# Last expert's first weights go to a third buffer and are asked for one matrix earlier

## The chip, the cores and the metric

One core of a Trainium2 chip runs the whole kernel; the other cores are idle. The metric is device time in microseconds (us), the median of the runs shown. Inputs and outputs are float32.

## The reference, cut to what matters

The model has a first block (a gated delta net and a retention mixer, each with a convolutional feed-forward) and a second block (a hyena and HGRN2 mixer, then a mixture of experts). The change touches the mixture alone: 512 tokens, 64 experts, two of them for each token.

```python
def expert_block(args):
    xe, e = args
    return (jax.nn.silu(xe @ w_gate[e]) * (xe @ w_up[e])) @ w_down[e]
...
h = h + hier_moe(rms_norm(h, norm_ffn[l]), w_router_group[l], w_router_expert[l],
                 w_gate[l], w_up[l], w_down[l])
...
h = rms_norm(h, norm_final)
```

`w_gate[e]` and `w_up[e]` are 1024 x 512, `w_down[e]` is 512 x 1024: 2 MB (2048 KB) each, 6 MB an expert, 384 MB in all, and each is read once.

## The kernel before, in words

All engines run stage by stage; the stages are written one after the other in each engine's program. Here the stage `Experts` and its end count. Each expert has 64 slots of tokens, so one pass over its weights does all its work; experts are taken in order 0 to 63, numbered e, with u = e mod 2.

**TensorE's order** (`tensor`, `step`). A step for expert e is: wait for e's gate and up weights; `project` (L4205 and L4206: up and gate, 32 matmuls in the trace, side by side in two halves of the array); `turn_act` (L4216) turns the activations of expert e - 1; `turn_x` (L4193) turns the tokens of expert e + 1; `down` (L4225) multiplies expert e - 1 with its down matrix. So the order at the end is: project 62, down 61, project 63, down 62, down 63, and each waits for all before it. The last step, for expert 63, has no `turn_x`, and its `project` is done in two halves of the rows: it starts when the first half of the weights is there and waits for the second half in the middle.

**Buffers.** There are two sets for gate and up weights and two for down matrices, used in turn, all in the arena. A third set for gate and up (`THIRD` = 2, in the room of `hT` and of the ring) is filled once, with the weights of expert 2, and not used again.

**SyncE's order** (`sync`). SyncE asks for all weights, on one queue (q1), and waits before each for its buffer to come free: gate and up of expert e when project e - 2 is done ("up" counts projections, with 2 added at the start), the down matrix of e when down e - 2 is done. A wait there holds back everything behind it. The end of its list, for the last experts:

```python
load_down(NE - 4, 0)          # L4173, down 60
load_up(NE - 2, 1)            # L4174, gate and up 62
load_down(NE - 3, 1)          # L4175, down 61
load_up_halves(NE - 1, 0)     # L4176, gate and up 63, four issues of 1 MB
for u in range(2):
    load_down(NE - 2 + u, u)  # L4178, down 62 and down 63
```

**After the last expert** come the scatter of its result (L4096, POOL), `FurtherBlocks` (its body is taken only if an expert has more than 64 tokens; no instruction of it is in the trace besides reading the count) and `Combine`: y rows are gathered (L4508), summed with the residual, normed and written out. Nothing of it starts before the last scatter has landed, apart from its turns of the residual on TensorE.

**Semaphores.** `Signals` counts by name; `SHARED` lets a name of one stage use a semaphore of an earlier stage, with the earlier count added to every wait.

Of the kernel before, what the change touches and what calls it, by code (L numbers as in the profile page):

```python
# [73 lines left out]
NE = N_GROUPS * PER_GROUP  # L74
# [93 lines left out]
class Steps:  # L168


    def __init__(self, eng, sem):
        self.eng, self.sem, self.n, self.shift = eng, sem, 0, 0
# [18 lines left out]
class Signals:  # L191
# [1 line left out]


    SHARED = {"heads_b": "heads_spread", "heads_e": "heads_eg", "heads_u": "heads_gram_q", "heads_v": "heads_gram", "heads_tok": "heads_system",
              "heads_A": "heads_queries", "heads_state": "heads_kb", "heads_scaled": "heads_vb", "norm_gated": "residual_shifted", "cond_in3": "residual_scaled"}

    def __init__(self, k, kind, **totals):
        self.k, self.kind = k, kind
# [361 lines left out]
class Setup:  # L561
# [20 lines left out]
    def sync(self, sp, cond):  # L582
        k = self.k
        sp.dma_start(k.ident[:], k.tables["t_ident"]).then_inc(k.sem("ident_in"), 16)
        self.first_loads = 1 + self.param_loads(sp, 0, "ident_in")
        cond.load_cond_w(sp)
        self.other_loads = sum(self.param_loads(sp, t, "params_in") for t in range(1, len(PARAM_TABLES)))
        sp.dma_start(self.x_in, k.ins["x"].rearrange("(t p) d -> p t d", p=P)).then_inc(k.sem("x_in"), 16)
# [794 lines left out]
class DeltaHeads(Signals):  # L1383
# [43 lines left out]
    def of(self, at, h):  # L1427
        return at[h // 2 % 2][h % 2]
# [2675 lines left out]
class Experts(Signals):  # L4104
# [4 lines left out]

    def __init__(self, k, m):  # L4110
        super().__init__(k, "moe", **{w: NE for w in ("x_turned", "x_copied", "act_turned")}, **{w: NE + 2 for w in ("up", "down", "silu", "acted")},
                         act_copied=NE + 1, y_copied=NE + 1, gate_in0=8 * NE, x_in0=8 * NE, y_out0=8 * NE, y_free=NE + 1)
        self.m = m

    def steps(self, eng, step):
# [11 lines left out]
    def sync(self, sp):  # L4127
        k, m = self.k, self.m
        for what in ("up", "down"):
            sp.sem_inc(self.sem(what), 2)  # L4130
        def load_w(e, u, what, freed, to, src, after=None):
            self.wait(sp, freed, e + 1 if after is None else after + 3)
            of = k.ins[src][bass.ds(e, 1)].rearrange("o (p k) n -> p (o k) n", p=P)
            sp.dma_start(to[u], of).then_inc(self.sem(f"{what}_in{u}"), 16)

        def load_up(e, u, after=None):
            load_w(e, u, "gate", "up", m.w_gate, "w_gate_2", after)
            load_w(e, u, "up", "up", m.w_up, "w_up_2", after)

        def load_up_apart(e):  # L4140
            of = lambda src: k.ins[src][e:e + 1].rearrange("o (p k) n -> p (o k) n", p=P)
            sp.wait_ge(k.sem("hn_turned"), TT)
            sp.dma_start(m.w_gate[self.THIRD], of("w_gate_2")).then_inc(k.sem("apart_in"), 16)
            for u in range(2):
                self.wait(sp, f"x_in{u}", 16)
            sp.dma_start(m.w_up[self.THIRD], of("w_up_2")).then_inc(k.sem("apart_in"), 16)

        def load_down(e, u):
            load_w(e, u, "down", "down", m.w_down, "w_down_2")

        def load_up_halves(e, u):
            self.wait(sp, "up", e + 1)
            for half in range(2):
                rows = slice(half * KD // 2, (half + 1) * KD // 2)
                for what, to, src in (("gate", m.w_gate, "w_gate_2"), ("up", m.w_up, "w_up_2")):
                    of = k.ins[src][e:e + 1].rearrange("o (p k) n -> p (o k) n", p=P)
                    sp.dma_start(to[u][:, rows], of[:, rows]).then_inc(k.sem("apart_in") if half else self.sem(f"{what}_in{u}"), 16)

        load_up(0, 0)
        load_up(1, 1)  # L4160
        load_down(0, 0)
        load_down(1, 1)
        load_up_apart(self.THIRD)
        load_up(3, 0, 0)
        load_down(2, 0)
        load_up(4, 1, 1)
        load_down(3, 1)
        load_up(5, 0)
        with sp.Fori(3, NE // 2 - 1) as i:
            for u in range(2):  # L4170
                load_down(i * 2 + u - 2, u)
                load_up(i * 2 + u, 1 - u)
        load_down(NE - 4, 0)  # L4173
        load_up(NE - 2, 1)  # L4174
        load_down(NE - 3, 1)  # L4175
        load_up_halves(NE - 1, 0)  # L4176
        for u in range(2):
            load_down(NE - 2 + u, u)  # L4178
        for u in range(2):
            self.wait(sp, f"y_out{u}", 16 * (NE // 2))  # L4180

    def tensor(self, pe):
        k, m = self.k, self.m
        pe.sem_inc(self.sem("silu"), 2)
        pe.sem_inc(self.sem("acted"), 2)
        pe.sem_inc(self.sem("act_copied"), 1)
        pe.sem_inc(self.sem("y_copied"), 1)
        upper, lower = slice(0, SLOTS), slice(SLOTS, 2 * SLOTS)


        def turn_x(u):
            for r in range(KD):
                ins = pe.transpose(k.ps[:, 0, r * SLOTS:(r + 1) * SLOTS], m.xe[u][:, r::KD], k.ident[0:SLOTS, 0:SLOTS])  # L4193
            ins.then_inc(self.sem("x_turned"), 1)

        def x_landed(i, u):
            self.wait(pe, f"x_in{u}", i * 16 + 16)

        def project(u, b, ahead, in_halves):
            for r in range(KD):  # L4200
                if r == KD - 1:
                    ahead()
                if r == KD // 2 and in_halves:
                    pe.wait_ge(k.sem("apart_in"), 64)
                pe.matmul(k.ps[upper, 2 + u, :], m.xeT[u][:, r, :], m.w_up[b][:, r, :], start=(r == 0), stop=(r == KD - 1))  # L4205
                ins = pe.matmul(k.ps[lower, 2 + u, :], m.xeT[u][:, r, :], m.w_gate[b][:, r, :], start=(r == 0), stop=(r == KD - 1))  # L4206
            ins.then_inc(self.sem("up"), 1)

        def act_ready(e):

            self.wait(pe, "acted", e + 2)
            self.wait(pe, "act_copied", e)

        def turn_act(u):
            for r in range(D_EXP // P):
                ins = pe.transpose(k.ps[:, 1, r * SLOTS:(r + 1) * SLOTS], m.act[u][:, r::D_EXP // P], k.ident[0:SLOTS, 0:SLOTS])  # L4216
            ins.then_inc(self.sem("act_turned"), 1)

        def down(e, u, i):
            self.wait(pe, f"down_in{u}", i * 16)  # L4220
            self.wait(pe, "act_copied", e + 1)
            self.wait(pe, "y_copied", e)
            for r in range(D_EXP // P):
                for h, half in enumerate(HALF_D):
                    ins = pe.matmul(k.ps[(upper, lower)[h], 6, :], m.actT[u][:, r, :], m.w_down[u][:, r, half], start=(r == 0), stop=(r == D_EXP // P - 1))  # L4225
            ins.then_inc(self.sem("down"), 1)

        def step(i, u, prev, next):
            e = i * 2 + u
            self.wait(pe, "x_copied", e + 1)  # L4230
            if isinstance(e, int) and e == self.THIRD:
                b = self.THIRD
                pe.wait_ge(k.sem("apart_in"), 32)
            elif isinstance(e, int) and e < self.THIRD:
                b = u
                self.wait(pe, f"gate_in{b}", 16)
                self.wait(pe, f"up_in{b}", 16)
            else:
                b = 1 - u
                self.wait(pe, f"gate_in{b}", i * 16 + 16 * u)  # L4240
                self.wait(pe, f"up_in{b}", i * 16 + 16 * u)
            self.wait(pe, "acted", e + 1)

            def ahead():
                if prev:
                    act_ready(e)
                if next:
                    x_landed(i + u, 1 - u)

            project(u, b, ahead, not next)  # L4250
            if prev:
                turn_act(1 - u)
            if next:
                turn_x(1 - u)
            if prev:
                down(e, 1 - u, i + u)

        x_landed(0, 0)
        turn_x(0)
        self.steps(pe, step)  # L4260
        act_ready(NE)
        turn_act(1)
        down(NE, 1, NE // 2)
# [497 lines left out]
```

## Time and profile before

| | |
|---|---|
| median of 3 runs | 3254.18 us (3249.32 to 3254.69) |
| profiled execution | 3252.95 us, span 3251.2 us |
| PE busy over the span | 2996.9 us (92%) |
| mean granted TensorE clock | 0.970 |
| share of the 16 DMA engines in slices 28 to 39 of 40 | 90% or more |
| rate there | 403 to 422 GB/s |

The span is from the first to the last instruction of the program. The stage of the experts fills about the last third of it, up to 3222 us; what follows is `Combine`.

### The profile page before, as it was taken

What the parts mean: (1) busy time and instruction counts of PE and PEld (TensorE: products, weight loads), DVE (VectorE), ACT (ScalarE), POOL (GpSimd) and SP (SyncE); (2) the same over time, 40 slices, a digit from 0 to 9 for tenths busy, and PEclk for the clock granted to TensorE, in tenths of its full rate; (3) what the DMA queues carried; (4) which work ended last, traced back from release to release, by engine and by line L of the source; (5) the groups of instructions that cost most, each with busy time, mean ns of one, the idle gap of its engine ahead of it and who ended that gap; (6) DMA issues with size and microseconds to landing.
All of it is one profiled execution on the core that took longest, in us unless ns stands there. A gap on an engine that the chain in (4) does not pass through costs nothing.

```text
span 3251.2 us, 39728 instructions
## 1 busy us (share of the span) xinstructions
PE 2996.9 (92%) x16024; PEld 2002.2 (62%) x16024; DVE 1128.2 (35%) x1839; ACT 774.4 (24%) x1100; POOL 898.6 (28%) x741
## 2 busy tenths in 40 slices
PE   7999999999999999999999899998888888888887
PEld 4777778878788667887879794454333333333333
DVE  4566585651610244224152675423111111111111
ACT  2435432232322233223143521111000000000001
POOL 2343534454353124444424240000111111111110
PEclk8999999999999999999999999998999989999999
DMA  7324355542223212223322121046999999999996
GB/s 256 91 79 141 120 182 171 192 131 75 85 90 104 65 35 82 91 90 110 84 60 80 39 84 55 1 168 245 408 411 422 415 406 408 410 413 404 406 406 256
DMA packets 255995, 631.54 MB, mean 194 GB/s; under 512 B 19217, under 2 KB 208690, under 8 KB 230525
## 3 DMA queue, kind: packets, MB, share of 16 engines
q1 hardware_dynamic: 245053, 619.23, 51.1%
q0 software_dynamic: 10240, 8.43, 0.8%
q8 instruction: 91, 1.49, 0.2%
q10 hardware_dynamic: 576, 2.10, 0.2%
q14 instruction: 35, 0.29, 0.0%
HBM read 633.88 MB, written 20.97 MB: 201 GB/s over the span
## 4 chain that ended last, share of the span: by engine, by line
PE 57%; DMA 20%; issue 7%; DVE 6%; PEld 5%; POOL 2%; ACT 2%; SPq 0%; PEldq 0%; DVEq 0%; POOLq 0%; ACTq 0%
DMA arena<-in_w_up 19%; PE ps L542 10%; PE ps L544 10%; PE ps L543 10%; PE ps L4205 8%; POOL ring_parts L425 2%; PEld ps L542 2%; PEld ps L544 2%; PE ps L3427 2%; PEld ps L543 2%; PE ps L3645 2%; PE ps L2482 1%; PE ps L2480 1%; PE ps L2481 1%; PE ps L2630 1%
## 5 line engine op out<-in xcount | busy, mean ns | idle before, releaser
L425 POOL TENSOR_TENSOR ring_parts<-ring,arena_parts 128x512 fp32r<-128x512 f32 x544 | 721.4, 1358 | 1028.4 <-ACT arena_parts L399 865.7
L542 PE MATMUL ps<-arena_parts,arena_parts 128*128 128x512 f32 (+1 forms) x2012 | 752.4, 374 | 16.7 <-POOL ring_parts L425 10.9
L544 PE MATMUL ps<-arena_parts,ring_parts 128*128 128x512 f32 (+1 forms) x2012 | 743.5, 370 | 0.0
L4205 PE MATMUL ps<-arena 128*64 128x512 f32 x1008 | 504.2, 659 | 152.1 <-DMA arena<-in_w_up 97.1
L543 PE MATMUL ps<-hT_parts,arena_parts 128*128 128x512 f32 (+1 forms) x1648 | 597.7, 363 | 0.0
L4206 PE MATMUL ps<-arena 128*64 128x512 f32 x1008 | 505.6, 660 | 0.0
L4205 PEld LDWEIGHTS ps<-arena 128*64 128x64 f32 x1008 | 146.8, 151 | 478.1 <-issue 475.9
L542 PEld LDWEIGHTS ps<-arena_parts,arena_parts 128*128 128x128 f32 x2012 | 380.5, 189 | 92.9 <-POOL ring_parts L425 14.3
L544 PEld LDWEIGHTS ps<-arena_parts,ring_parts 128*128 128x128 f32 x2012 | 380.6, 189 | 69.4
L399 ACT ACTIVATE arena_parts<-ring 128x2048 fp32r<-128x2048 f32 (+1 forms) x104 | 208.9, 2012 | 614.1 <-PE ps L544 570.4
L543 PEld LDWEIGHTS ps<-hT_parts,arena_parts 128*128 128x128 f32 x1648 | 311.0, 189 | 50.3 <-issue 0.2
L4295 DVE TENSOR_SCALAR arena<-ps 128x256 f32<-128x256 f32 x64 | 27.1, 424 | 838.7 <-PE ps L4216 838.7
L4096 POOL DMA_INDIRECT y_rows<-ring,y_of x64 | 64.7, 1011 | 839.6 <-ACT ring L4272 824.7
L4225 PE MATMUL ps<-arena 128*64 128x512 f32 x1024 | 233.8, 598 | 1.1 <-DMA arena<-in_w_down 1.1
L543 PE MATMUL ps<-arena_parts,arena_parts 128*128 128x512 f32 x544 | 216.4, 398 | 0.0
L4278 ACT ACTIVATE arena<-ps 64x512 f32<-64x512 f32 x64 | 38.0, 593 | 643.8 <-PE ps L4206 643.8
L4206 PEld LDWEIGHTS ps<-arena 128*64 128x64 f32 x1008 | 146.7, 151 | 0.0
L4225 PEld LDWEIGHTS ps<-arena 128*64 128x64 f32 x1024 | 68.2, 136 | 114.8 <-issue 109.3
L543 PEld LDWEIGHTS ps<-arena_parts,arena_parts 128*128 128x128 f32 x544 | 103.4, 190 | 25.0 <-issue 1.2
L4272 ACT ACTIVATE ring<-ps 128x512 f32<-128x512 f32 x64 | 38.2, 597 | 285.6 <-PE ps L4225 285.6
L2068 DVE SCALAR_TENSOR_TENSOR xT<-ps,mod,xT 128x512 f32<-128x512 f32 x28 | 21.0, 749 | 216.5 <-PE ps L544 216.4
L4091 POOL DMA_INDIRECT ring<-x_rows,x_of x64 | 61.5, 961 | 120.5 <-DVE y_of L4070 88.8
(615 smaller groups left out, 3623.7 us busy)
## 6 DMA issues: line engine op xcount, KB each, us to landing
arena<-in_w_down SPq DMA_DIRECT2D x64, 2048.0 KB, 23.1
arena<-in_w_gate SPq DMA_DIRECT2D x62, 2048.0 KB, 18.0
arena<-in_w_up SPq DMA_DIRECT2D x62, 2048.0 KB, 22.4
ring<-in_ffn_up SPq DMA_DIRECT2D x44, 1024.0 KB, 5.1
arena<-in_ada_w SPq DMA_DIRECT2D x14, 2048.0 KB, 9.9
ring<-in_ret_w_in SPq DMA_DIRECT2D x24, 1024.0 KB, 5.2
ring<-in_ffn_down SPq DMA_DIRECT2D x16, 1408.0 KB, 7.0
ring<-in_gdn_w_in SPq DMA_DIRECT2D x16, 1024.0 KB, 6.0
```

The lines of the kernel that those rows point to most:

```text
L399: act.activation(self.upper(room, n, kt, cols) if to is None else to, self.slot(n, kt, cols), ACT.Copy).then_inc(self.core.sem("chunk_roun ...
L425: ins = pool.tensor_tensor(lower[:, at], whole[:, at], upper[:, at], ALU.subtract)
L542: pe.matmul(out, upper[:, r], self.upper[r][:, part], start=(r == 0), stop=False)
L543: pe.matmul(out, upper[:, r], self.lower[r][:, part], start=False, stop=False)
L544: ins = pe.matmul(out, lower[:, r], self.upper[r][:, part], start=False, stop=(r == self.tiles - 1))
L3427: ins = pe.matmul(self.bank(j), w[:, r, j % 2 * P:(j % 2 + 1) * P], self.source(r), start=(first and r == rows[0]), stop=(last and r == ro ...
L3645: ins = pe.matmul(out(q), self.dft[:, q, t, at], of(q)[:, t, :], start=False, stop=(t == 1))
L4091: return pool.indirect_dma_start(m.xe[u], None, k.x_rows, at, bounds_check=T - 1, oob_is_err=False)
L4096: return pool.indirect_dma_start(k.y_rows, at, m.y_halves[u], None, bounds_check=2 * CHOICES - 1, oob_is_err=False)
L4205: pe.matmul(k.ps[upper, 2 + u, :], m.xeT[u][:, r, :], m.w_up[b][:, r, :], start=(r == 0), stop=(r == KD - 1))
L4206: ins = pe.matmul(k.ps[lower, 2 + u, :], m.xeT[u][:, r, :], m.w_gate[b][:, r, :], start=(r == 0), stop=(r == KD - 1))
L4225: ins = pe.matmul(k.ps[(upper, lower)[h], 6, :], m.actT[u][:, r, :], m.w_down[u][:, r, half], start=(r == 0), stop=(r == D_EXP // P - 1))
```

## The change

The gate and up weights of expert 63 go into the third set of buffers in place of set 0, and SyncE asks for them right behind those of expert 62, ahead of the down matrix of expert 61. Their wait is for projection 2, the last reader of the third set. The two halves get semaphores of their own, which share those of an earlier stage. TensorE's last step waits on these and reads the third set.

```diff
-              ... "cond_in3": "residual_scaled"}
+              ... "cond_in3": "residual_scaled", "moe_last_in0": "mixer_in_copied", "moe_last_in1": "ffn_convolved"}
...
+                         last_in0=32, last_in1=32, act_copied=NE + 1, ...
...
         def load_up_halves(e, u):
-            self.wait(sp, "up", e + 1)
+            self.wait(sp, "up", self.THIRD + 3)
...
-                    sp.dma_start(to[u][:, rows], of[:, rows]).then_inc(k.sem("apart_in") if half else self.sem(f"{what}_in{u}"), 16)
+                    sp.dma_start(to[self.THIRD][:, rows], of[:, rows]).then_inc(self.sem(f"last_in{half}"), 16)
...
         load_up(NE - 2, 1)
+        load_up_halves(NE - 1, 0)
         load_down(NE - 3, 1)
-        load_up_halves(NE - 1, 0)
...
                 if r == KD // 2 and in_halves:
-                    pe.wait_ge(k.sem("apart_in"), 64)
+                    self.wait(pe, "last_in1", 32)
...
+            elif not next:
+                b = self.THIRD
+                self.wait(pe, "last_in0", 32)
             else:
                 b = 1 - u
```

## Rows read from the trace of the kernel before

**Rows 1.** Windows of the stage's middle and of its end: busy times, TensorE clock, DMA.

```profile
core 0: us, PE busy (x) PEld busy (x) DVE busy (x) ACT busy (x) POOL busy (x), PEclk, DMA share, GB/s
2300.00:3140.00 840.00, 698.13 (x3180) 284.35 (x3180) 90.17 (x159) 63.46 (x107) 105.68 (x108) 0.93 1.00 410
...
3183.00:3188.00 5.00, 5.00 (x29) 2.44 (x28) 1.70 (x3) 0.59 (x1) 0.00 (x0) 1.00 0.84 305
...
3198.00:3204.30 6.30, 6.30 (x31) 2.14 (x32) 1.28 (x2) 0.60 (x1) 0.99 (x1) 1.00 0.58 208
3189.41:3218.15 28.74, 27.59 (x132) 11.03 (x132) 3.13 (x6) 2.38 (x4) 2.98 (x3) 1.00 0.60 245
```

**Rows 2.** Chain that ended last, 3160 to 3222: start, us, what.

```profile
3164.22 24.95 DMA arena<-in_w_up
...
3198.01 3.61 PE ps L4225 x16
3201.63 12.77 DMA arena<-in_w_down
3214.40 0.08 issue
```

**Rows 3.** Timeline of SyncE's issues at the end: start, us of the issue itself.

```profile
3163.84 0.34 SPq L4134 DMA_DIRECT2D arena<-in_w_gate  x1
3164.22 0.43 SPq L4134 DMA_DIRECT2D arena<-in_w_up  x1
3168.94 0.33 SPq L4134 DMA_DIRECT2D arena<-in_w_down  x1
3183.04 0.33 SPq L4157 DMA_DIRECT2D arena<-in_w_gate  x1
...
3184.36 0.67 SPq L4157 DMA_DIRECT2D arena<-in_w_up  x1
```

**Rows 4.** DMA issues in 3168 to 3170: KB, us from issue to landing.

```profile
arena<-in_w_down SPq DMA_DIRECT2D x1, 2048.0 KB, 25.2
```

**Rows 5.** DMA issues in 3184.3 to 3185, the last of the four halves.

```profile
arena<-in_w_up SPq DMA_DIRECT2D x1, 1024.0 KB, 19.9
```

**Rows 6.** Timeline of TensorE: first matmuls of project 62, down 61, project 63, down 62, down 63.

```profile
3189.41 0.61 PE L4205 MATMUL ps<-arena 128*64 128x512 f32 x1 [1.31 <-DMA arena<-in_w_up]
...
3197.94 3.65 PE L4225 MATMUL ps<-arena 128*64 128x512 f32 x16
3201.42 0.59 PE L4205 MATMUL ps<-arena 128*64 128x512 f32 x1
...
3209.64 3.65 PE L4225 MATMUL ps<-arena 128*64 128x512 f32 x16 [0.56 <-DMA arena<-in_w_down]
...
3214.48 3.65 PE L4225 MATMUL ps<-arena 128*64 128x512 f32 x16 [0.56 <-DMA arena<-in_w_down]
```

**Rows 7.** Windows of TensorE alone, each from one down's end to the next project's end.

```profile
3154.76:3163.74 8.98, 7.02 (x32) 1.00 1.01 424
2315.43:2329.84 14.41, 9.56 (x34) 0.76 1.01 422
2347.93:2361.48 13.55, 8.65 (x32) 0.87 1.02 428
2380.40:2394.61 14.21, 9.64 (x33) 0.76 1.01 411
2412.96:2426.09 13.13, 8.71 (x32) 0.87 1.01 400
3168.89:3182.94 14.05, 9.79 (x34) 0.76 1.00 404
2299.73:2310.28 10.55, 7.02 (x34) 1.00 1.02 402
...
2602.15:2616.11 13.96, 10.02 (x33) 0.76 0.97 401
```

More of the change, by code:

```diff
@@ L195 @@
     SHARED = {"heads_b": "heads_spread", "heads_e": "heads_eg", "heads_u": "heads_gram_q", "heads_v": "heads_gram", "heads_tok": "heads_system",
-              "heads_A": "heads_queries", "heads_state": "heads_kb", "heads_scaled": "heads_vb", "norm_gated": "residual_shifted", "cond_in3": "residual_scaled"}
+              "heads_A": "heads_queries", "heads_state": "heads_kb", "heads_scaled": "heads_vb", "norm_gated": "residual_shifted", "cond_in3": "residual_scaled", "moe_last_in0": "mixer_in_copied", "moe_last_in1": "ffn_convolved"}
     def __init__(self, k, kind, **totals):
@@ L4111, in __init__ @@
         super().__init__(k, "moe", **{w: NE for w in ("x_turned", "x_copied", "act_turned")}, **{w: NE + 2 for w in ("up", "down", "silu", "acted")},
-                         act_copied=NE + 1, y_copied=NE + 1, gate_in0=8 * NE, x_in0=8 * NE, y_out0=8 * NE, y_free=NE + 1)
+                         last_in0=32, last_in1=32, act_copied=NE + 1, y_copied=NE + 1, gate_in0=8 * NE, x_in0=8 * NE, y_out0=8 * NE, y_free=NE + 1)
         self.m = m
```

## The prediction

> **What bounds the kernel now.** I read the page first: TensorE is busy 92% of the span, but in the last third the DMA engines are at 90% or more too, so the averages don't say which of the two ends the stage of the experts. The windows do. Over 840 us of its middle the DMA share is 1.00 at 410 GB/s, while PE is busy 698 of 840 us [rows 1]. The weights are the bound; TensorE waits a little for almost every expert. At 410 GB/s 2 MB (2.097e6 bytes) take 5.1 us, and every matrix asked for queues behind those asked for before.
>
> At the end this changes. The chain of waits goes from the up weights of expert 62 (asked for at 3164.22, landed 24.95 us later, at 3189.17) into TensorE's work, and from 3198.01 it runs through down 61 (3.61 us), whose end lets SyncE ask for the last down matrix; that lands at 3214.40, 12.77 us later [rows 2]. Beside that chain TensorE has one of its own, just as long. From the first matmul of project 62 at 3189.41 to the end of down 63, some 3.67 us after 3214.48, it is busy 27.59 of 28.74 us at full clock; what is missing is two pauses of 0.56 us [rows 1, 6], each just after a `turn_act`, while VectorE copies the turned activations. The page's DMA releaser on these two rows is only the wait that came last. So from 3189.41 on the end is decided by TensorE working through a fixed list, and it ends 0.08 us after the last weights would allow [rows 2].
>
> **What the change removes.** SyncE's wait for projection 61 goes: now it issues the halves at 3183.04, 14.1 us after down 61 [rows 3]. That wait bought nothing visible: project 63 starts at 3201.42, straight behind down 61, with no pause in front of it [rows 6]. Its first half had landed, and the second was there at 3184.36 + 19.9 = 3204.26 [rows 3, 5], while the middle of a projection of 7.02 us [rows 7] that starts at 3201.42 is at 3204.9. The new condition (projection 2) is met long before (the stage's middle, from 2300 on, is experts behind it), so the four issues follow at once: gate and up 62 took 0.34 and 0.43 us to issue, the last half 0.67 [rows 3]; four at 0.33 to 0.67 us are 1.3 to 2.7 us, so SyncE is through with them between 3165.9 and 3167.4, and down 61, whose buffer comes free at 3168.94, is asked for when it was before. Cost of the issues: nothing, covered by that wait; were the cover gone, the request would still queue far behind other weights. The new semaphore names and TensorE's other wait are the same number of instructions: nothing, from no row better than this count.
>
> **What it moves.** 4 MB now stand in the queue ahead of down 61. Before, down 61 was asked for at 3168.94 and landed 25.2 us later, at 3194.14 [rows 3, 4], 3.8 us before TensorE wanted it (3197.94). The halves followed by 3204.26, so 4 MB took 10.1 us. Reordering does not change the sum of bytes: gate and up 62 still land at 3189.17, the halves behind them at about 3199.3, and down 61 closes the same 6 MB at 3204.26. TensorE starts 0.08 us after a landing [rows 2], so at 3204.34. It is through with project 62 and the two turns at 3198.01 [rows 2]. **The stall is 3204.34 - 3198.01 = 6.3 us.**
>
> The Trainium skill ("DMA: Bandwidth & Descriptors", Specifications) gives 435 GB/s as the ceiling of a core's DMA fabric; as an estimate from that page, 6 MB behind 3189.17 would be through at 3203.6 and the stall would be 5.7 us. The rows run at 410 GB/s and 10.1 us for 4 MB, so the trace is a little slower than the page's ceiling, and the measured landing stands in the sum.
>
> What is queued behind the stalled matmul: all of TensorE's rest. Project 63 has its weights early and can't use it, since it is written behind down 61. From down 61 on the list is the same (down 61, project 63, down 62, down 63, busy without a gap but the two pauses), so the stall goes to the end in full. What is late next: SyncE's request for down 63 waits for down 61 and moves from 3201.63 to 3204.34 + 3.6 = 3208.0 plus what the clock costs. By then only down 62 is in front of it. Even with the 12.77 us of before it lands at 3220.7, and TensorE wants it at 3214.48 + 6.3 = 3220.8 or later (both move alike with the clock): just hidden.
>
> **The clock.** TensorE waits 6.3 us, longer than anywhere in this stage. After the five longest waits here (idle is window less busy: 4.85, 4.90, 4.42, 4.57 and 4.26 us) the granted clock of the stretch is 0.76 or 0.87, that is, part of the following projection ran at 1.2 instead of 2.4 GHz, and the projections took 9.56, 8.65, 8.71, 9.64 and 9.79 us in place of 7.02 [rows 7]. That is 1.6 to 2.8 us more, mean 2.25. Bounds: nothing (after 3.53 us idle, 7.02 us at clock 1.00) and 3.0 us (10.02 us after 3.94 idle) [rows 7]. Before, the clock from 3189.41 on is 1.00 [rows 1], so all of it is new. I take **2.25 us**, the mean of the rows nearest in length of wait; the slow part now falls on down 61 and the start of project 63, which are as dense as a projection.
>
> **Sum:** 6.3 + 2.25 = 8.6 us. `Combine` follows the last scatter and shifts as it is. The profiled execution took 3252.95 us (1.75 us outside its span), so it would be 3261.5; on the median of the three runs, 3254.18, it is 3262.8. These executions lie on both sides of each other's values, so I take 3262.2 between them.
>
> **Rivals.**
> *Hidden anyway (3253 to 3254, not slower).* The halves would have to ride in idle time of the DMA engines, so that down 61 still lands by 3198.0. For it: between 3183 and 3188, where the halves came late, the share fell to 0.84, and in 3198 to 3204.3, while weights were still outstanding, to 0.58 [rows 1]: some of the 16 engines had run out of work and others had not. Against it: 16% of 5 us is 0.8 us of all engines, and the later idle time comes after the point that counts; 6.3 us are needed. If all of the 0.8 us helps, the stall is 5.5. And a landing is that of the last engine, which had no idle time. 12%.
>
> *Earlier is better (faster).* With the halves early, the end is freed from SyncE's wait. The Trainium skill ("DMA: Bandwidth & Descriptors", Rules for kernel authors) advises issuing a DMA early and waiting late. Here the most it can give, taking both pauses of 0.56 us and the 0.08 us, is 1.2 us, 3253.0 on the median, because TensorE's own list from 3189.41 is full [rows 1, 6]; more needs project 62 to start earlier, and its weights are asked for ahead of everything that moves. 5%, which covers an unlucky median too.
>
> *Stall without the clock (3260.5).* The grant stays up through 6.3 us of idling, as it did after 3.53 us [rows 7]. Against it: all five waits over 4.2 us lost it. 7%.
>
> *The last matrix is late too (about 3273).* Down 63, asked for 6.3 to 9.3 us later, takes as long as down 61 did (25.2 us) instead of 12.77 [rows 2, 4]: 12.4 us more, of which only the part of the clock's cost that falls behind down 61 (3 us at most) is hidden, so 9 to 12 us on top of 8.6. It decides from about 12.8 us to landing up. Against it: less is queued in front of it than before. 4%.
>
> **How the numbers follow.** The forecast holds 72%: stall 5.5 to 6.5, clock 1.6 to 3.0, so 3260 to 3264 with 1 us on either side for the median of few runs (an estimate: those shown span 5 us). A change under 0.2% (6.5 us) can't be told from none. The range from 3256.5 to 3266 leaves out the case at 3273, most of the hidden case and the faster one, under 2 in 10. Slower by over 0.2%: the forecast (72), the late matrix (4) and a sliver of the clock case, less the low edge of the forecast: 0.75. Same: hidden and most of the clock case: 0.20. Faster: 0.05.
>
> **What would show it.** In the profile after: the four issues at L4157 right behind up 62, about 18 us earlier; the down matrix asked for next with some 35 us to landing in place of 25.2; a wait of about 6 us in front of down 61 (L4225) put down to `in_w_down`; clock below 1.00 in the 6 us behind it; no wait in front of project 63; the end of down 63 about 8.6 us later. It would be wrong if down 61 lands before project 62 is through, if project 62 starts later than its weights land (each us of that takes one off the stall), or if a later wait swallows the shift.

## The result and the profile after

| | before | after |
|---|---|---|
| median of 9 runs each | 3252.93 us | 3261.23 us |
| range | 3249.32 to 3256.74 | 3257.79 to 3264.13 |
| profiled execution | 3252.95 us, span 3251.2 | 3257.79 us, span 3256.1 |

The ratio is 1.0025, 95% interval 1.0016 to 1.0034: the change made the kernel 8.3 us slower. The profiled execution of after is the quickest of its nine, and its span is only 4.9 us longer than that of before. Two things outside the part that the change touches make up the rest: project 62 starts at 3186.82, in the trace of before at 3189.41 [rows 6], and from the end of down 63 to the end of the program it is 31.6 us here and 33.1 us there. What the change does lies between these two points, so the two traces are compared from the start of project 62 to the end of down 63.

SyncE's timeline after (start, us of the issue):

```profile
3161.71 0.34 SPq L4134 DMA_DIRECT2D arena<-in_w_gate  x1
3162.09 0.43 SPq L4134 DMA_DIRECT2D arena<-in_w_up  x1
3162.57 0.43 SPq L4157 DMA_DIRECT2D hT<-in_w_gate  x1
...
3163.99 0.43 SPq L4157 DMA_DIRECT2D ring<-in_w_up  x1
3166.81 41.47 SPq L4134 DMA_DIRECT2D arena<-in_w_down  x3
```

The four issues at L4157 now stand right behind those of expert 62; in [rows 3] they came 14.1 us after the request for down 61. They take 1.85 us in all, inside the wait for down 59, so down 61 is still asked for at 3166.81, 4.72 us behind the up matrix of expert 62, as before (3164.22 and 3168.94, also 4.72). The last row merges the requests for down 61, 62 and 63. What became of the first of them, by the list of DMA issues in 3166.5 to 3167.5 (KB, us to landing):

```profile
arena<-in_w_down SPq DMA_DIRECT2D x1, 2048.0 KB, 34.7
```

It was 25.2 us [rows 4]. The same request, made at the same place behind the up matrix of expert 62, lands 9.5 us later. TensorE's timeline, and the chain of waits (start, us, what):

```profile
3186.82 0.61 PE L4205 MATMUL ps<-arena 128*64 128x512 f32 x1 [1.16 <-DMA arena<-in_w_up]
...
3201.59 6.32 PE L4225 MATMUL ps<-arena 128*64 128x512 f32 x16 [6.17 <-DMA arena<-in_w_down]
3214.71 0.69 PE L4216 MATMUL ps<-ident,arena 64*128 64x64 f32 x4
3215.96 3.65 PE L4225 MATMUL ps<-arena 128*64 128x512 f32 x16 [0.56 <-issue]
...
3220.79 3.65 PE L4225 MATMUL ps<-arena 128*64 128x512 f32 x16 [0.56 <-DVE arena L4298]
```

```profile
3166.81 34.73 DMA arena<-in_w_down
3201.55 0.04 issue
3201.59 6.32 PE ps L4225 x16
```

Down 61 (the first L4225 here) waits 6.17 us for its matrix, where [rows 6] had no pause, and then takes 6.32 us instead of 3.65. Behind it nothing else is new: project 63 follows with no wait, and the two pauses of 0.56 us are the old ones. Note the second releaser: here the profile names VectorE's copy (L4298), where [rows 6] named a DMA; the pause is the same.

Windows of after: the stall, down 61, and the whole stretch from project 62 to the end of down 63.

```profile
core 0: us, PE busy (x) PEld busy (x) DVE busy (x) ACT busy (x) POOL busy (x), PEclk, DMA share, GB/s
3195.42:3201.59 6.17, 0.00 (x1) 0.00 (x1) 1.28 (x2) 0.00 (x0) 0.00 (x0) 0.61 0.21 88
3201.59:3207.74 6.15, 6.15 (x16) 1.85 (x18) 0.00 (x0) 0.00 (x0) 0.00 (x0) 0.56 0.10 40
...
3186.82:3224.46 37.64, 30.33 (x132) 11.64 (x132) 3.14 (x6) 2.39 (x4) 2.99 (x3) 0.86 0.44 178
```

The stretch is 37.64 us against 28.74 [rows 1], 8.9 us longer: 6.17 us of waiting, and 2.74 us more of busy time (30.33 against 27.59) at a granted clock of 0.56 behind it. The same 132 matmuls are in both.

What the wait was for is in the kept trace too: a load tells of its landing with sixteen increments of its semaphore. For down 61 fourteen of them came between 3190.79 and 3193.10, before TensorE was through with the turns at 3195.42; the last two came at 3201.53 and 3201.55. So the whole wait of 6.17 us was for two parts of sixteen. It is no new thing: in the trace of before the fourteenth increment for down 61 came at 3184.85 and the sixteenth at 3194.10. There the lag of the last increment behind the fourteenth grows through the stage, from under 1 us for the first loads to 8 us and more for the last ones before the end. The prediction took its landings from the rows, where this lag is contained; it said that a landing is that of the last engine, but not how far the last lags.

### The profile page after: what moved, and what is told of

Its sections match the earlier page's. It is cut to its first block, busy times and chain, and to the rows that moved or that the text cites. A ratio compares the mean times of both kernels' runs of the same rounds, so it can differ in the third digit from the quotient of the medians.

```text
span 3256.1 us, 39727 instructions
## 1 busy us (share of the span) xinstructions
PE 2994.6 (92%) x16024; PEld 1997.9 (61%) x16024; DVE 1126.4 (35%) x1839; ACT 775.1 (24%) x1100; POOL 899.2 (28%) x741
## 4 chain that ended last, share of the span: by engine, by line
PE 57%; DMA 20%; issue 7%; DVE 6%; PEld 5%; POOL 2%; ACT 2%; SPq 0%; PEldq 0%; DVEq 0%; POOLq 0%; ACTq 0%
DMA arena<-in_w_up 18%; PE ps L542 10%; PE ps L544 10%; PE ps L543 10%; PE ps L4205 9%; POOL ring_parts L425 2%; PEld ps L542 2%; PEld ps L544 2%; PE ps L3427 2%; PEld ps L543 2%; PE ps L3645 2%; PE ps L4225 1%; DMA arena<-in_w_down 1%; PE ps L2482 1%; PE ps L2480 1%
## 5 line engine op out<-in xcount | busy, mean ns | idle before, releaser
L4205 PE MATMUL ps<-arena 128*64 128x512 f32 x992 | 496.5, 659 | 152.4 <-DMA arena<-in_w_up 105.1
L4206 PE MATMUL ps<-arena 128*64 128x512 f32 x992 | 497.8, 660 | 0.0
L4298 DVE TENSOR_SCALAR arena<-ps 128x256 f32<-128x256 f32 x64 | 27.2, 425 | 847.3 <-PE ps L4216 847.3
L4225 PE MATMUL ps<-arena 128*64 128x512 f32 x1024 | 236.5, 604 | 7.3 <-DMA arena<-in_w_down 6.2
L4225 PEld LDWEIGHTS ps<-arena 128*64 128x64 f32 x1024 | 68.9, 138 | 123.0 <-issue 112.6
```

## The experiments

Times are medians beside runs of the kernel before on the same chip; the ratio and its 95% interval are estimated from all runs of both, so the ratio need not be that of the two medians. "Stretch" is the time from the start of project 62 to the end of down 63 in the profile (28.74 before, 37.64 after).

**The buffer without the order.** From the changed kernel:

```diff
-        load_up_halves(NE - 1, 0)
         load_down(NE - 3, 1)
+        load_up_halves(NE - 1, 0)
```

> Third buffer and early condition kept, old order: the four halves of expert 63 are asked for behind the down matrix of expert 61. Theory (a stall of TensorE in front of down 61, made by the order of the queue): down 61 lands as before, about 25 us after its request, TensorE waits for nothing there, and the time is that of the kernel before within 2 us, about 3253. No gain either, although the halves are asked for some 14 us earlier than before, since project 63 did not wait for them. Rival (the third buffer, its other place in memory, or the early request itself costs the time): about 3261, as the changed kernel.

3253.15 us against 3253.22, ratio 1.0003 (0.9994 to 1.0012). The first of the four requests, and one window, of TensorE alone:

```profile
3166.66 0.43 SPq L4157 DMA_DIRECT2D hT<-in_w_gate  x1
...
core 0: us, PE busy (x), PEclk, DMA share, GB/s
3186.49:3215.22 28.73, 27.59 (x132) 1.00 0.57 227
```

The stretch is that of before to 0.01 us. The halves were asked for at 3166.66, 13.5 us earlier relative to project 62 than before, and that gave nothing: the third buffer costs nothing here and gains nothing.

**The order without the buffer.** From the kernel before:

```diff
-        load_down(NE - 3, 1)
         load_up_halves(NE - 1, 0)
+        load_down(NE - 3, 1)
```

> The kernel before with the two requests swapped and nothing else: the halves still go into set 0 and still wait for projection 61, and the request for the down matrix of expert 61 stands behind that wait. Theory: the same 6 MB lie between the weights of expert 62 and the landing of down 61, so it lands at the same place, 6.2 us too late, and the clock falls after it as in the changed kernel: 8 to 9 us slower than before, about 3261. Rival (the buffer): no slower than before, 3253.

3260.96 us against 3253.22, ratio 1.0026 (1.0015 to 1.0036). SyncE's last requests for down matrices (the first of the three is down 61) and TensorE's timeline:

```profile
3182.71 25.71 SPq L4134 DMA_DIRECT2D arena<-in_w_down  x3
...
3186.74 0.61 PE L4205 MATMUL ps<-arena 128*64 128x512 f32 x1 [1.00 <-DMA arena<-in_w_up]
...
3201.70 6.35 PE L4225 MATMUL ps<-arena 128*64 128x512 f32 x16 [6.36 <-DMA arena<-in_w_down]
```

The same wait and the same slow down 61, though here the down matrix is asked for only at 3182.71. Asked for 16 us later, it lands in the same place (14.9 us behind the start of project 62, in the changed kernel 14.7); what stood ahead of it was the same. The increments show how: fourteen of the sixteen came later than in the changed kernel (the fourteenth at 3198.37), but the last two at 3201.14 and 3201.66, and TensorE waits for the last. With the run above, the whole loss lies in the swapped order.

**Half of it ahead.** From the changed kernel:

```diff
-        def load_up_halves(e, u):
+        def load_up_halves(e, halves):
...
-            for half in range(2):
+            for half in halves:
...
-        load_up_halves(NE - 1, 0)
+        load_up_halves(NE - 1, (0,))
         load_down(NE - 3, 1)
+        load_up_halves(NE - 1, (1,))
```

> The changed kernel with the first half of expert 63's weights (2 MB) ahead of down 61 and the second half behind it. Theory: down 61 lands 5.1 us later than before instead of 10.1, while TensorE could start it 3.8 us after the old landing: a stall of about 1.2 us, and after so short a wait the clock stays up, so 1 to 2 us slower than before (3254 to 3255). Rival (any move ahead of down 61 costs the same, or the cost goes with the bytes): 4 us or more slower.

3255.36 us against 3253.22, ratio 1.0006 (0.9997 to 1.0015): 2.1 us, which the interval does not tell from nothing. The trace is clearer (its `down` is one line lower in this file). The row of `down`, and the window of the stretch:

```profile
3196.74 3.65 PE L4226 MATMUL ps<-arena 128*64 128x512 f32 x16 [1.35 <-DMA arena<-in_w_down]
...
3186.79:3216.95 30.16, 27.66 (x132) 1.00 0.58 232
```

A wait of 1.35 us, and down 61 at full speed behind it; the stretch is 30.16 us, 1.4 more than before.

**6 MB ahead.** From the changed kernel:

```diff
+        load_down(NE - 2, 0)
         load_down(NE - 3, 1)
-        for u in range(2):
-            load_down(NE - 2 + u, u)
+        load_down(NE - 1, 1)
```

> The changed kernel with the down matrix of expert 62 ahead of that of expert 61 as well, so that 6 MB are moved ahead of down 61. Theory: down 61 lands another 5.1 us later, the stall grows from 6.2 to 11.3 us and the clock costs 2 to 3 us as before; down 63 is asked for that much later, but so is everything that needs it: 13 to 14 us slower than before, about 3266.5. Rival (a fixed price of the move): 8 us slower, 3261.

3266.4 us against 3252.54, ratio 1.0043 (1.0029 to 1.0057): 13.9 us.

```profile
3209.58 5.43 PE L4225 MATMUL ps<-arena 128*64 128x512 f32 x16 [11.08 <-DMA arena<-in_w_down]
```

The waits for 2, 4 and 6 MB ahead are 1.35, 6.17 and 11.08 us: 4.8 to 4.9 us for each further 2 MB. Against the start of project 62 the landing itself moved by 5.2, 10.0 and 14.9 us; the first 3.8 us of that are the time by which down 61 had been early before. This order also holds the request for down 61 back, until down 60 is done (3188.48); as in the order-only run, the landing follows what stands ahead of it. The price of the clock did not grow with the wait: down 61 took 5.43 us here, 6.32 after the shorter one.

**The stall filled with work.** The changed kernel, ahead of down 61:

```diff
+            if isinstance(e, int) and e == NE - 2:
+                for r in range(7):
+                    pe.matmul(k.ps[:, 4, :], k.ident[:], m.w_up[b][:, r, :], start=True, stop=True)
```

> The changed kernel with seven matmuls whose result nobody reads (128x512, about 6 us at full clock) on TensorE just ahead of down 61, so that it works through the stall. Theory (6.2 us of stall and 2.7 us of clock are two terms): down 61 starts at the same place behind its landing but takes 3.65 us instead of 6.32: about 2.5 us faster than the changed kernel, 6 us slower than the one before, about 3259. Rival (down 61 is slow for another reason, such as its matrix still arriving): no faster than the changed kernel.

3259.4 us against 3253.22, ratio 1.002 (1.0011 to 1.0029): 6.2 us slower than before, some 2 us less than the change. The interval of the time alone could not tell this from the changed kernel; the timeline does (the seven extra matmuls are counted as 14 there):

```profile
3198.86 6.28 PE L4260 MATMUL ps<-arena,ident 128*128 128x512 f32 x14
3205.25 3.65 PE L4225 MATMUL ps<-arena 128*64 128x512 f32 x16
...
3190.34:3225.47 35.13, 33.87 (x146) 1.00 0.51 202
```

The extra matmuls end at 3205.14, the matrix lands at 3205.21, and down 61 then takes 3.65 us; the stretch is 35.13 us at clock 1.00: 6.4 us over before. So the slow 6.32 us were the clock behind the wait, not a matrix still on its way.

**Project 63 ahead of down 61.** The changed kernel, with TensorE's list turned to fit:

```diff
+            last = isinstance(e, int) and e - NE
+            if last == -1:
+                down(e - 1, u, i)
             if prev:
                 turn_act(1 - u)
...
-            if prev:
+            if prev and last != -2:
                 down(e, 1 - u, i + u)
```

> The changed kernel with two parts of TensorE's list swapped: project 63 stands ahead of down 61. Theory (the loss is TensorE's fixed order: it waits for down 61 while the weights of project 63 are there): project 63 fills the stall, so no wait of 6 us and no fall of the clock; down 61 starts near 7 us later than in the kernel before, its landing long past. From project 62 to the end of down 63 TensorE then needs what it did before, 28.7 us, plus up to 3 us of waiting for down 63, whose request moves behind down 61 (some 8 us to landing, as in the changed kernel). So 0 to 3 us slower than before, 3253 to 3256, and 5 us or more faster than the changed kernel. Rival (the longer queue itself costs the time): no faster than the changed kernel, 3261.

3257.6 us against 3252.54, ratio 1.0013 (1.0004 to 1.0022): 5.1 us slower than before and so about 3 us quicker than the change (8.3). The 6 us wait is gone, as the theory has it, but the expected 0 to 3 us slower than before was too little, and the expected 5 us or more faster than the change too much. TensorE's timeline and windows:

```profile
3197.22 0.74 PE L4205 MATMUL ps<-ring,arena 128*64 128x512 f32 x1 [0.78 <-DVE arena L4297]
3205.83 3.60 PE L4225 MATMUL ps<-arena 128*64 128x512 f32 x16
...
3217.37 5.35 PE L4225 MATMUL ps<-arena 128*64 128x512 f32 x16 [2.47 <-DMA arena<-in_w_down]
```

```profile
3197.22:3205.83 8.61, 8.61 (x32) 0.80 0.14 59
3217.37:3222.76 5.39, 5.35 (x16) 0.68 0.02 6
```

Two new pauses, each with a fall of the clock behind it: 0.78 us until VectorE has copied the turned tokens (before, down 61 stood in between), then project 63 at 8.61 us for 7.02; and 2.47 us for the last matrix, whose request still waits for down 61, then down 63 at 5.35 for 3.65.

**The last matrix without its wait.** The same, with the last down matrix in the room of gate set 0, asked for once project 61 is done (only SyncE's part of the edit is shown):

```diff
...
-        for u in range(2):
-            load_down(NE - 2 + u, u)
+        load_down(NE - 2, 0)
+        self.wait(sp, "up", NE)
+        sp.dma_start(self.last_down(), k.ins["w_down_2"][NE - 1:NE].rearrange("o (p k) n -> p (o k) n", p=P)).then_inc(k.sem("apart_in"), 16)
...
```

> The kernel with project 63 ahead of down 61, and in addition the down matrix of expert 63 goes into the room of gate set 0, which is free once project 61 is done, so that it is asked for right behind that of expert 62 and not behind down 61. Theory: of the 6.2 us by which the work from project 62 to the end of down 63 is longer there than in the kernel before, the 2.5 us of waiting for the last matrix and the 1.7 us of low clock after it go; what stays is the pause of 0.8 us in front of project 63 and the 1.6 us of low clock behind it: 31.1 us from project 62 to the end, 2 to 3 us slower than before, about 3255. Rival (the last landing is late for another reason than its request): a wait of 2 us or more in front of down 63 stays, about 3258.

3254.3 us against 3252.75, ratio 1.0009 (1.0 to 1.0018).

```profile
3189.00 0.61 PE L4209 MATMUL ps<-arena 128*64 128x512 f32 x1 [1.67 <-DMA arena<-in_w_up]
...
3198.38 0.64 PE L4209 MATMUL ps<-ring,arena 128*64 128x512 f32 x1 [0.79 <-DVE arena L4305]
...
3214.92 3.65 PE L4233 MATMUL ps<-arena 128*64 128x512 f32 x16 [0.56 <-DVE arena L4309]
```

The wait for the last matrix is gone. From 3189.00 to the end of down 63 (3214.92 + 3.67) are 29.6 us, 0.85 more than before, where 31.1 was expected: the pause of 0.79 us is there, but this time with no fall of the clock behind it (project 63 takes 6.92 us to the start of down 61). The profiled execution is the quickest of eleven; whether the clock stayed up in the others is not known. So most of the loss can be had back with two more changes around it, and neither of the two was quicker than the kernel before.

**Fourteen DMA engines.** The kernel before, gate and up of expert 62 in two pieces each:

```diff
+            for rows in (slice(0, 126), slice(126, P)):
+                sp.dma_start(to[1][rows], of[rows]).then_inc(self.sem(f"{what}_in1"), 16)
...
```

> The kernel before, with gate and up of expert 62 each loaded as 126 partitions and 2 partitions in place of 128 at once, which should put the larger part on fourteen of the sixteen DMA engines. In the traces few DMA engines still work while the last 2 MB are outstanding (share 0.10). If the late engines are the two left out, the weights of expert 62 and all behind them land up to 9 us earlier (share near 1.0 to the last landing), and the end, then set by TensorE, comes about 1 us earlier. If they are not, a share near 0.1 still stands before the last landing and the time is the same or some us longer.

One execution, 3275.99 us, some 23 us slower: a clear miss. Two windows of all engines:

```profile
3163.00:3176.00 13.00, 5.05 (x28) 2.38 (x28) 1.70 (x3) 1.19 (x2) 1.97 (x2) 0.82 1.05 291
3176.00:3211.00 35.00, 14.57 (x60) 5.57 (x60) 1.70 (x3) 1.19 (x2) 1.01 (x1) 0.70 0.93 286
```

The DMA engines are as busy as ever and move 286 GB/s in place of 410 [rows 1]; project 62 waits 19.92 us. The increments speak against the late engines being the two left out: the two pieces of a matrix gave sixteen, of which twelve had come by 3179.00 (gate) and 3189.61 (up), and the other four came 12 us or more later. If the large piece ran on fourteen engines and the small one on two, at least two of the fourteen were late. Why pieces of 126 and 2 partitions are slow was not followed up.

## Why the prediction was right

**The bound.** TensorE's fixed list from project 62 on decides the end, and having weights earlier gives nothing: shown by the run that keeps the third buffer and the early request but not the order, which has the same stretch to 0.01 us, and by the filled stall.

**Nothing gained by what was removed, nothing paid for the issues.** Both as forecast: no wait in front of project 63 before or after, and the request for down 61 at its old place.

**The stall.** Forecast 6.3 us, measured 6.17; the landing some 35 us after the request, measured 34.73. The argument that a swap leaves the sum of bytes and so the place of the last landing is carried by the order-only run, where the request itself comes 16 us later than in the changed kernel (3182.71 against 3166.81, project 62 starting within 0.1 us) and the wait is 6.36 us. The 4 MB moved the landing by 10.0 us against project 62, where the sum had 10.1. The stall is a wait for the last two of sixteen parts, and the sum came out because its landings are those of the last part; the other fourteen were there 2.3 us before TensorE wanted them. That the stall would be gone without the lag is argued, not shown: no run takes the lag away.

**The clock.** Forecast 2.25 us from the mean of the five longest waits, measured 2.67 on down 61, within the stated 0 to 3.0; the filled stall shows it to be a term of its own. That the mean came within 0.4 us is in part luck: the cost was 1.8 us after the longer wait of 11.08 us, and 1.6 us or nothing after pauses of 0.8 us.

**What is late next.** Down 63 was forecast just hidden even at the old 12.77 us to landing; it took 8.0 us from its request, and landed at 3215.97, 4.8 us before TensorE started on it. By then no other weights were outstanding, and its sixteen increments came within 1.1 us of each other. The case at 3273 did not come near. In the run with project 63 first, where TensorE came to it sooner behind the request, 2.47 us of it did show.

**The sum.** 8.6 us forecast, 8.9 in the profiled stretch, 8.3 between the medians. The forecast of 3262.2 lies 1 us over the measured 3261.23: 0.7 us of it is the base (3253.6 was taken, between the profiled execution and the median of three, and the median of nine is 3252.93), 0.3 us the change itself.

**The rivals.** "Hidden anyway" had this for it, that DMA engines would be idle, and they were: share 0.21 during the stall. It did not help, since the last two parts of the matrix came 8.4 us behind the others. "Earlier is better" falls with the run of the buffer alone, which asks earlier for the same weights without harm and gains nothing. "Stall without the clock" was wrong for the change itself, and is what the filled stall makes of it.

## What to carry to other kernels

On a queue that is full, asking earlier for one thing means that all it passes lands later: look for who waits for those, and for their slack in time (here 3.8 us against 10 us of passing weights), before looking at who gets the early data. If the consumer works through a fixed list, keep the queue in the order of the list first; in these runs a spare buffer for a transfer that nothing waited for gained nothing. A landing is the last of sixteen parts: see how far the last lags behind the others before taking a wait for a matter of the rate. Count the clock with each stall of TensorE: here 6.2 us of waiting cost 8.9.

## What the runs showed of the hardware beyond what was expected

- Two of the sixteen parts of a weight load came late, and later and later through the stage: in the trace of before from under 1 us behind the other fourteen to 8 us and more. Down 63 of the changed kernel, asked for when no other weights were outstanding, had all sixteen within 1.1 us. In the changed kernel's stall of 6.17 us the 16 engines were busy for a share of 0.21 and moved 88 GB/s, and TensorE waited for the last two parts. Why two lag was not tested.
- The cost of the clock comes with short pauses as well, and not each time: a pause of 0.78 us in front of project 63 was followed by 8.61 us at a granted clock of 0.80 in one kernel, and one of 0.79 us by 6.92 us in the other. After 11.08 us of idling it cost 1.8 us, after 6.17 us 2.7 us (one trace each).
- In one execution with two 128-partition loads split into 126 and 2 partitions, the rate was 286 to 291 GB/s for 48 us, in place of 410.
